# Norms computed in two halves of the tokens, and the modulation products moved away from them

**Profiler page.** The page is one execution under the profiler, slowest core; times in us unless marked ns, Lnnn a source line. Parts: engine busy times, 40 slices in busy tenths (PEclk is TensorE's granted clock), DMA queues, the critical chain, the costliest instruction groups (busy, mean ns, idle before and its releaser), DMA issues.

```text
span 2170.2 us, 33393 instructions
## 1 busy us (share of the span) xinstructions
PE 2062.0 (95%) x14480; PEld 1890.8 (87%) x14480; DVE 951.7 (44%) x1669; ACT 751.7 (35%) x1362; POOL 22.6 (1%) x45
## 2 busy tenths in 40 slices
PE   5999989999989999999989999999999899999997
PEld 3985688889979999999989766888999799999996
DVE  3245676333453343333443466942344533333334
ACT  5535544222353131322344355342232522222232
POOL 0000000000000000000000000000000000000000
PEclk9999999999999999999999999999999999999998
DMA  8210012453223233233342100125422222222221
GB/s 349 70 49 11 1 35 79 164 187 124 72 88 115 78 107 117 99 99 106 122 140 70 40 1 1 45 57 201 158 80 70 96 78 69 78 70 78 76 78 49
DMA packets 52002, 195.88 MB, mean 90 GB/s; under 512 B 6032, under 2 KB 6096, under 8 KB 51088
## 3 DMA queue, kind: packets, MB, share of 16 engines
q1 hardware_dynamic: 48384, 174.61, 24.1%
q0 software_dynamic: 3472, 19.14, 2.3%
HBM read 187.79 MB, written 5.93 MB: 89 GB/s over the span
## 4 chain that ended last, share of the span: by engine, by line
PE 86%; DVE 7%; ACT 3%; DMA 2%; issue 2%; SPq 0%; DVEq 0%; ACTq 0%
PE ps L533 68%; PE ps L635 3%; PE ps L781 2%; PE ps L644 2%; PE ps L757 2%; DMA w_raw<-in_stream 2%; PE ps L582 2%; PE ps L811 1%; PE ps L786 1%; DVE w_lo_parts L1265 1%; ACT scratch L1113 1%; DVE scratch L1538 1%; DMA scratch<-in_first 1%; PE ps L704 1%; PE ps L886 1%
## 5 line engine op out<-in xcount | busy, mean ns | idle before, releaser
L533 PE MATMUL ps<-h_hi_parts,w_hi_parts 128*128 128x320 f32 x2176 | 507.4, 315 | 18.1 <-DVE h_lo_parts L1265 11.8
L533 PE MATMUL ps<-h_lo_parts,w_hi_parts 128*128 128x320 f32 x2176 | 499.0, 311 | 0.0
L533 PE MATMUL ps<-h_hi_parts,w_lo_parts 128*128 128x320 f32 x2176 | 498.6, 311 | 0.0
L1265 DVE TENSOR_TENSOR w_lo_parts<-w_raw,w_hi_parts 128x512 fp32r<-128x512 f32 x464 | 299.0, 687 | 315.5 <-ACT w_hi_parts L981 314.8
L981 ACT CAST w_hi_parts<-w_raw 128x512 fp32r<-128x512 f32 x464 | 263.7, 617 | 497.8 <-PE ps L533 497.8
L533 PEld LDWEIGHTS ps<-h_hi_parts,w_hi_parts 128*128 128x128 f32 x2176 | 364.0, 189 | 48.6 <-DVE h_lo_parts L1265 20.9
L533 PEld LDWEIGHTS ps<-h_hi_parts,w_lo_parts 128*128 128x128 f32 x2176 | 366.4, 189 | 0.0
L533 PEld LDWEIGHTS ps<-h_lo_parts,w_hi_parts 128*128 128x128 f32 x2176 | 366.3, 189 | 0.0
L533 PE MATMUL ps<-hid_hi_parts,w_hi_parts 128*128 128x320 f32 x1280 | 293.3, 310 | 3.3 <-DVE merged L1580 3.3
L533 PE MATMUL ps<-hid_lo_parts,w_hi_parts 128*128 128x320 f32 x1280 | 292.0, 309 | 0.0
L533 PE MATMUL ps<-hid_hi_parts,w_lo_parts 128*128 128x320 f32 x1280 | 291.9, 309 | 0.0
(11 more groups left out here) (224 smaller groups left out, 1818.2 us busy)
## 6 DMA issues: line engine op xcount, KB each, us to landing
w_raw<-in_stream SPq DMA_DIRECT2D x312, 512.0 KB, 3.6
scratch<-in_first SPq DMA_DIRECT2D x10, 512.0 KB, 14.0
small_weights<-in_small POOLq DMA_DIRECT2D x2, 2048.0 KB, 10.4
h_scratch<-in_first SPq DMA_DIRECT2D x6, 512.0 KB, 16.9
x<-in_xT POOLq DMA_DIRECT2D x2, 1280.0 KB, 11.2
x<-in_xT POOLq DMA_DIRECT2D x8, 320.0 KB, 4.6
x_kept<-x POOLq DMA_DIRECT2D x8, 320.0 KB, 2.5
x<-x_kept POOLq DMA_DIRECT2D x8, 320.0 KB, 4.6
```

What stands on the lines that cost most here:

```text
L533: ins = mm(pair(o)[:, h, :], w[:, s % 2, k, :], a[:, k, h * HALF:(h + 1) * HALF], start=(first and n == 0), stop=(last and n == 2))
L1265: return tt(dst, full, hi.bitcast(F32), ALU.subtract)
```

**Starting point.**

| what | us |
|---|---|
| time, median of three runs | 2166.69 |
| profiled execution, its own time | 2172.02 |
| its span | 2170.2 |
| TensorE (PE) busy | 2062.0 (95%) |
| VectorE (DVE) busy | 951.7 (44%) |
| ScalarE (ACT) busy | 751.7 (35%) |
| one tile of 48 products of 320 columns | 7.24 |
| one load of ScalarE's function table | 1.28 |

**Computes.**

```python
def layer(x, cond, p, ctx):
    mod = (jax.nn.silu(cond) @ p['w_mod'] + p['b_mod'])[:, None, :]
    shift1, scale1, gate1, shift2, scale2, gate2 = jnp.split(mod, 6, axis=-1)
    h = rms_norm(x, p['norm1_g']) * (1 + scale1) + shift1
    out, ctx_out = mixer(h, p, ctx)
    x = x + gate1 * out
    h2 = rms_norm(x, p['norm2_g']) * (1 + scale2) + shift2
    x = x + gate2 * (jnp.square(jax.nn.relu(h2 @ p['w_ff1'])) @ p['w_ff2'])
    return x, ctx_out
...
def rms_norm(x, g=None):
    y = xf * lax.rsqrt(jnp.mean(xf * xf, axis=-1, keepdims=True) + NORM_EPS)
```

**Change tried.**

- Every norm but the first computes its factor for the second half of the tokens (columns 320 to 639) and then for the first half. The last two tiles ahead of a norm are computed by halves: the second half of both, then the first half of both. The mean square of the second half stands inside the products of the first half.
- VectorE multiplies x by the gain and the factor in one operation, ScalarE only adds the shift and rounds, and VectorE subtracts the high part from the sum with the shift. The column groups of the first half are 128 and 192 columns.
- The first two tiles behind a norm go through the second half first, then the first half. The splits of their weights and the last add to x stand between the operations of the norm's first pass.
- In the first norm of all, odd blocks are scaled and shifted by VectorE, even ones by ScalarE.
- No modulation pair stands next to a norm any more. In layer 1, two more stand behind mix tiles; in layer 0, four stand behind feed-forward tiles 1 to 4 (before: two, behind 1 and 2), and 12 (before: 10) behind every fourth tile from 13 on.
- The output is stored by halves.

```diff
 def mods_after(s):
     l, i = divmod(s, PER)
-    if MIX0 + 3 <= i < MIX0 + (15 if l == 0 else 13):
+    if MIX0 + 3 <= i < MIX0 + 15:
         return 1
-    if i in (OUT0 + KT - 1, PER - 1):
-        return 2 if i < PER - 1 or l == 0 else 0
-    if l == 0 and i in (FF0 + 1, FF0 + 2):
+    if l == 0 and FF0 + 1 <= i < FF0 + 5:
         return 1
-    if l == 0 and FF0 + 2 * KT <= i < FF0 + 7 * KT:
+    if l == 0 and FF0 + 12 <= i < FF0 + 60:
         return int((i - FF0) % 4 == 1)
     return 0
...
+            def half_mean_square(h, n, squared):
+                pe.wait_ge(sums, e.at(sums, n))
+                mm(ps[:, 4 + h, 0:HALF], tab(C_ONE), M[:, 0, half_cols(h)], start=True, stop=False)
+                pe.wait_ge(half_squared, e.at(half_squared, squared))
+                mm(ps[:, 4 + h, 0:HALF], tab(C_ONE), M[:, KT - 1, half_cols(h)],
+                   start=False, stop=True).then_inc(meansq, 1)
+
+            def last_two(b, o, i, hi, lo):
+                for p, h in enumerate(HALVES):
+                    for j in range(2):
+                        if p == 0:
+                            tile_ready(i + j)
+                            banks_read(o + j)
+                        for k in range(KT):
+                            half_step(o + j, e.layer * PER + i + j, k, h, hi, lo)
+                            if p == 1 and j == 0 and k == 3:
+                                half_mean_square(HALVES[0], 2 * b + 1, 4 * b + 2)
+                        if p == 1:
+                            modulation(i + j)
+
+            def first_two(o, i, n, behind):
+                for p, h in enumerate(HALVES):
+                    lag = LAG * (p + 1)
+                    for k in range(KT + lag):
+                        if k < KT:
+                            pe.wait_ge(h_ready, e.at(h_ready, 2 * KT * n + KT * p + k + 1))
+                            if p == 0 and k == 0:
+                                tile_ready(i)
+                                banks_read(o)
+                            first_step(o, i, k, h, p)
+                        if k >= lag:
+                            if p == 0 and k == lag:
+                                tile_ready(i + 1)
+                                banks_read(o + 1)
+                            first_step(o + 1, i + 1, k - lag, h, p)
+                        if behind and p == 0 and k == 4:
+                            half_mean_square(HALVES[1], 2 * n, 4 * n)
...
+            def norm(n, layer, b, i):
+                act.wait_ge(mod_read, 6 * layer + (2 if n == 0 else 5))
+                for p, h in enumerate(HALVES):
+                    for k in range(KT):
+                        act.wait_ge(xhat, e.at(xhat, 2 * KT * n + KT * p + k + 1, layer))
+                        for g, cols in half_groups(h):
+                            ins = fn(hh[:, k, cols], M[:, k, cols], ACT.Identity,
+                                     bias=modv[:, 3 * n * KT + k, g:g + 1])
+                        ins.then_inc(h_hi, 1)
+                        if p == 0 and k == 3:
+                            last_square(b, i)
+                        if p == 0 and k == 5:
+                            act.preload_act_table_set(LN)
+                    if p == 0:
+                        half_norm_factor(HALVES[1], 2 * b + 2, e.layer)
...
-            def norm(n, ahead=2):
-                dve.wait_ge(rstd, e.at(rstd, n))
-                for k in range(KT + ahead):
-                    if k < KT:
-                        tt(M[:, k, :], x[:, k, :], R, ALU.mult).then_inc(xhat, 1)
-                    if k >= ahead:
-                        norm_low(n, k - ahead)
+            def norm(n, layer, b, o, i, gate, ahead=2):
+                dve.wait_ge(mod_read, 6 * layer + (2 if n == 0 else 5))
+                for p, h in enumerate(HALVES):
+                    dve.wait_ge(rstd, e.at(rstd, 2 * b + p + 1))
+                    for k in range(KT + ahead):
+                        if k < KT:
+                            for g, cols in half_groups(h):
+                                ins = stt(M[:, k, cols], x[:, k, cols], aff[:, n, k, g:g + 1], R[:, cols],
+                                          ALU.mult, ALU.mult)
+                            ins.then_inc(xhat, 1)
+                        if k >= ahead:
+                            j = k - ahead
+                            dve.wait_ge(h_hi, e.at(h_hi, 2 * KT * n + KT * p + j + 1, layer))
+                            for g, cols in half_groups(h):
+                                ins = stt(hl[:, j, cols], M[:, j, cols], modv[:, 3 * n * KT + j, g:g + 1],
+                                          hh[:, j, cols].bitcast(F32), ALU.add, ALU.subtract)
+                            ins.then_inc(h_ready, 1)
+                        if p == 0 and k == 2:
+                            split_next(i)
+                            modulation(i)
+                        if p == 0 and k == 3:
+                            half_sum(b, 1)
+                        if p == 0 and k == 4:
+                            last_add(o + 1, gate)
+                        if p == 0 and k == 6:
+                            split_next(i + 1)
+                            modulation(i + 1)
```

More of the change, by code:

```diff
@@ L214, in __init__, with at @@
         self.n, self.layer = 0, 0
-    def at(self, sem, n):
+    def at(self, sem, n, layer=None):
         per, start = self.per_layer[id(sem)]
-        return self.layer * per + n + start
+        return (self.layer if layer is None else layer) * per + n + start
     def link(self, ins):
@@ L284, in build @@
         mod_read = sem("mod_read")
[L285 to L291, removed]
+        x_squared = sem("x_squared", 2 * (KT - 2), KT)
+        half_mm = sem("half_mm", 4)
+        half_added = sem("half_added", 4)
+        half_squared = sem("half_squared", 8)
+        sums = sem("sums", 4, 1)
+        meansq = sem("meansq", 4, 1)
+        rstd = sem("rstd", 4, 1)
+        first_hat = sem("first_hat")
+        first_scaled = sem("first_scaled")
+        xhat = sem("xhat", 4 * KT, -2 * KT)
+        h_hi = sem("h_hi", 4 * KT)
+        h_ready = sem("h_ready", 4 * KT)
         lora_sq = sem("lora_sq", 1)
@@ L441, in first_space, with half_cols, half_groups @@
             return H[:, (n - 10) * D:(n - 9) * D]
+        def half_cols(h):
+            return slice(h * HALF, (h + 1) * HALF)
+        def half_groups(h):
+            return ((0, slice(0, CTX)), (1, slice(CTX, HALF))) if h == 0 else ((1, slice(HALF, TOK)),)
         def unit_bank(u):
@@ L475, in _ @@
                 sp.dma_start(raw[:, j, :, :].rearrange("p k n -> p (k n)"), stream[t]).then_inc(raw_in[j], 16)
[L476 to L479, removed]
+            for n in range(2 * KT):
+                k, cols = n % KT, half_cols(HALVES[n // KT])
+                sp.wait_ge(fin_y, n + 1)
+                sp.dma_start(yT[:, k, cols], M[:, k, cols]).then_inc(y_out, 16)
+            sp.wait_ge(y_out, 32 * KT)
         @block.gpsimd
@@ L547, in product, with half_step @@
                     k_step(o, e.layer * PER + i, k, hi, lo, k == ks[0], k == ks[-1])
+            def half_step(o, s, k, h, hi, lo):
+                for n, (w, a) in enumerate(((wh, hi), (wh, lo), (wl, hi))):
+                    last = mm(pair(o)[:, h, :], w[:, s % 2, k, :], a[:, k, half_cols(h)],
+                              start=(k == 0 and n == 0), stop=(k == KT - 1 and n == 2))
+                if k == KT - 1:
+                    last.then_inc(mm_done if h == HALVES[1] else half_mm, 1)
@@ L549, in two_products, with first_step @@
+            def first_step(o, i, k, h, p):
+                s = e.layer * PER + i
+                for n, (w, a) in enumerate(((wh, hh), (wh, hl), (wl, hh))):
+                    last = mm(pair(o)[:, h, :], w[:, s % 2, k, :], a[:, k, half_cols(h)],
+                              start=(k == 0 and n == 0), stop=(k == KT - 1 and n == 2))
+                if k == KT - 1 and p == 1:
+                    last.then_inc(mm_done, 1)
             def two_products(o, i, hi, lo, ready, at0):
@@ L598, in modulation, with mean_square @@
                     mod_pair(n)
-            def mean_square(n):
-                pe.wait_ge(sums, e.at(sums, n))
+            def mean_square():
+                pe.wait_ge(sums, 1)
                 for h in range(2):
-                    mm(ps[:, 4 + h, 0:HALF], tab(C_ONE), M[:, 0, h * HALF:(h + 1) * HALF], start=True, stop=False)
-                pe.wait_ge(x_squared, e.at(x_squared, KT * n))
+                    mm(ps[:, 4 + h, 0:HALF], tab(C_ONE), M[:, 0, half_cols(h)], start=True, stop=False)
+                pe.wait_ge(x_squared, KT)
                 for h in range(2):
-                    last = mm(ps[:, 4 + h, 0:HALF], tab(C_ONE), M[:, KT - 1, h * HALF:(h + 1) * HALF],
-                              start=False, stop=True)
+                    last = mm(ps[:, 4 + h, 0:HALF], tab(C_ONE), M[:, KT - 1, half_cols(h)], start=False, stop=True)
                 last.then_inc(meansq, 1)
```

(128 more changed lines are left out.)

16 lines of the change are left out of this document (7 added, 9 removed).

**Estimate beforehand.** TensorE, busy 2062 of 2170 us, was taken to bound the kernel. Pairs +6.4 and about +2, norms +1, last norm -2.5 and first norm -1.5 summed to about +5.4 us: 2172 us, range 2159 to 2185.

**Outcome.** Run time went up by 0.66%.

The changed kernel takes 2181.93 us (median of eight runs, 2178.85 to 2187.25); the kernel before, run beside it, 2167.12 us. The ratio is 1.0066, 95% interval 1.0053 to 1.0079: 0.66% slower, 14.8 us by the medians. The profiled execution took 2183.07 us, its span 2181.2 us against 2170.2 us.

What follows compares the result with a forecast made beforehand.

Steps and rivals of the forecast that it cites:

- the forecast's own way to slower: Norms: TensorE, blocked for the second tile, falls to its lower clock and takes 4 us longer per norm, 2184 us.
- six pairs out of the norms' idle time: Six pairs of 1.06 us now stand unhidden between products: +6.4 us, plus about 2 us of waits for weights.
- 2 us of its idle time: Second norm of layer 0, kernel before: two pairs used about 2 us of at most 13.4 us lost per norm.
- no gain per norm: First two tiles behind a norm: late second split and the second half's own factor leave their end as before.
- +1 us in all: Norms: no gain per norm and a half mean square inside the product, together +1 us.
- 27 to 28 us: Behind a norm: the first two tiles end about 27 to 28 us after the last product, as before.
- The forecast's 20.8 us: VectorE per norm: 32 half operations, half in two pieces, 20.8 us at most, less for operands outside PSUM.
- the 2.5 us of the forecast: Last norm: saves half of its 6.46 us of outputs, less the later add, -2.5 us.
- 1.5 were forecast: First norm: should start and feed faster, -1.5 us.
- the rival explanation: Norms, longer-trail test: VectorE's larger number of operations bounds them, so time stays within 2 us of 2182; no chance given.

**Why the prediction was right, and where it was not.**

The forecast was 2172 us with a range of 2159 to 2185, and the time is 2181.93 us: inside, and on the side that was forecast, but nearly three times as far from the kernel before (14.8 us in place of 5.4). It lies nearer to the forecast's own way to slower, TensorE falling to its lower clock in the norms, which gave 2184 us.

The main cause of the outcome is one order in TensorE's program behind the norms, on top of a cost that was forecast. It concerns three norms, the second of layer 0 and both of layer 1. Each is made in two passes, one for each half of the tokens, and the first two tiles behind it are interleaved two blocks apart. So behind three half steps TensorE waits for the weights of the second tile (3.67 us in the norm of layer 0, 3.20 and 3.66 us in the two of layer 1), whose split VectorE does only behind its seventh step. The mean square for the second pass stands behind that wait and behind nine products of the second tile, and VectorE then waits 5.8 us for the factor made from it (6.7 and 6.5 us in layer 1). With that one distance put from two blocks to six (the longer trail), the mean square of the norm in layer 0 came 4 us earlier, VectorE's wait fell to 2.7 us, the three norms fell from 92.6 to 78.46 us, and the kernel took 2169.36 us, 1.0004 of the time before, where the change as it is has 1.0066. The forecast cost is that of the modulation pairs, which left the norms' idle time: 7.8 us with the pairs moved alone. It is still there with the longer trail, paid for by norms that are shorter than the 87.05 us of the kernel before. Splitting the second tile's weights earlier, the other way to take the wait out, was not tried.

Point by point:

- That six pairs out of the norms' idle time would cost their own time and some waiting, 8.4 us together, was right. With the pairs moved alone the kernel took 7.8 us more, and the norm in layer 0 was as long without its pairs as with them (27.83 and 27.90 us). The forecast took the two pairs of that norm as 2 us of its idle time; they had 1.06 and 1.90 us, which changes nothing in its sum.
- That the halves would bring no gain per norm, because the second tile's split comes late and the second pass waits for its own factor, was right as a mechanism. The term that was off is its size: "+1 us in all". Behind the last product the three norms took 29.1, 30.9 and 32.6 us against 27.9, 28.8 and 30.4, which is 5.5 us more, and in front of them the half mean square inside the last tiles added 1.1 to 1.2 us to each, 3.5 us together: 9 us and not 1. The forecast had seen both waits, but took the end of the two tiles as "27 to 28 us" behind the last product, as before.
- The forecast's 20.8 us for VectorE's operations in a norm added up their single times, and expected less outside PSUM. Measured, the single times are the same there (546, 413 and 347 ns against 543, 409 and 351), but operations without a gap between them overlap: the 32 pieces of the second pass took 9.6 us where their single times add up to 12.1.
- The strongest way to slower that was named, TensorE at its lower clock behind the wait for the second tile, is part of the gap: the granted clock in the three norms was 0.82, 0.72 and 0.79 in place of 0.88, 0.88 and 0.89, and with the longer trail 0.86, 0.87 and 0.88. For the same products TensorE was busy 66.6 us in the three norms, and 61.1 us with the longer trail; how much of these 5.5 us the end of the norms felt was not taken apart. In two of the norms the clock fell behind the wait for the second tile: in layer 0 products stand 0.27 us apart from 623.79 us, at a granted clock of 0.50, and 0.147 us apart from 628.5 us, at 1.00. The Trainium skill, "TensorE: Matmul & The Clock Gate", section "HAM oscillation — how this bites in real kernels", describes waits for data that send the clock back to half rate, so that the next work starts slowly; the traces of these two norms agree. In the first norm of layer 1 the clock was at 0.50 ahead of that wait already (products 0.27 us apart from 1112.51 us), behind waits of 1.09, 0.20 and 0.62 us.
- The last norm of all gave more than the 2.5 us of the forecast: from the last product to the end 13.0 us in place of 18.94, less the 1.1 us of the half mean square in front, so 4.8 us. Half of the outputs are done before the last sum, which the forecast had; the shorter mean square, factor and store that follow were no term of it.
- The first norm gave 1.4 us where 1.5 were forecast: from its first operation with the factor to the same event ahead of the mixers 97.48 us (32.38 to 129.86) in place of 98.89 us (32.07 to 130.96).
- The factor is made twice per norm now, and each time a load of ScalarE's function table, 1.28 us, stands between Ln and Exp (the second one at 629.14 us in the norm of layer 0). The Trainium skill, "ScalarE: Activation LUTs", section "What ACT_TABLE_LOAD costs", gives about 1283 ns for the load, and the trace agrees; a set that holds both functions, which its section "Table sets: the hidden batching unit" names, was not tried here.

By the stretches of the two profiled executions the sum is, against before: norms +5.5, half mean squares +4.6 (four of them, 1.1 to 1.2 us each), the pairs' new places +9.4 (the three stretches that took them in: 2.96, 5.40 less one half mean square, and 2.10), the end -5.9, the start -1.1 (the 1.4 us above, less 0.3 us by which the first factor came later), and +1.7 us in the last feed-forward part, where no pair and no norm lies. Those 1.7 us are TensorE's clock: behind a wait of 2.35 us for the weights of the tile after the norm, the first 7.21 us of that part ran at a granted clock of 0.76, where the kernel before had 1.00 and the same wait with the longer trail was followed by 1.00. The sum is 14.2 us, and the medians differ by 14.8. The two profiled executions differ by 11.0 us, because the projections and mixers took 3 us less in the one of the changed kernel.

VectorE's larger number of operations, the rival explanation, costs time too, but the loss goes without touching it. With the first half of the tokens in one piece (context tokens then with the latent tokens' scale and shift) the kernel took 2172.1 us, 9.8 us less than the changed kernel, and the three norms became 7.1 us shorter, although VectorE's wait for the second factor was 6.8 us in the norm of layer 0. With the longer trail VectorE did all of its operations, the kernel took 12.6 us less, and the loss was gone. In both, TensorE's clock in the norms of layer 1 was higher too, so neither number is the price of one thing alone. In the norm of layer 0, where the longer trail left TensorE's busy time as it was (20.48 us), the norm became 3.9 us shorter; that is the cleanest price of the order here.

What is open: the longer trail with the pairs in idle time again. The pairs could not simply go back: with them in their old places the second one waited 10.35 us for its weights, because its ring buffer is freed by the second tile's split, and the kernel took 2197.34 us.

**What to carry to other kernels.**

When a reduction is cut into halves so that the next stage can start early, look at everything that the second half's factor stands behind in each engine's program, not only at the data it needs: here a product that could have waited held up the one that the next factor hung on. Work that fills a gap is free only as long as the gap is there (here six pairs of products cost 7.8 us once they stood elsewhere), so a change that closes gaps has to count that work at its full price, and has to see first whether the gap closes. And an operation on the matrix engine that is put between products, to make something early, delays those products by its whole time, here 1.1 us for each half mean square.

**What the runs showed of the hardware that was not expected.**

TensorE's clock did not follow from the length of the idle time alone. With the pairs moved and the old norms, TensorE was idle for 1.96 us ahead of the mean square in all three norms; in two of them the first four operations of the mean square took 1.34 us and in one 2.21 us, at the lower clock. TensorE's timeline around those two norms of layer 1, 1098 to 1135 us and 1680 to 1697 us:

```profile
1103.54 2.21 PE L601 MATMUL ps<-merged,tables 128*128 128x320 f32 x4 [1.96 <-DVE merged L1303]
...
1685.65 1.34 PE L601 MATMUL ps<-merged,tables 128*128 128x320 f32 x4 [1.96 <-DVE merged L1303]
```

The tile behind the last norm of layer 1 shows the same: behind a wait of 2.35 us the granted clock was 0.76 in the changed kernel (1728.79 to 1736.00 us) and 1.00 with the longer trail (1711.92 to 1719.00 us).

With the longer trail the mean square for the second pass itself ran at the lower clock (1.27 us in place of 0.70 us for its first two operations) and still came 4 us earlier.
